# Two units of a recurrence's projection, parted around the score products of an attention head

## The chip, the cores and the metric

The kernel runs on one core of one Trainium2 chip. The metric is the time of one execution in microseconds (us), the median over runs. Engines are named as in the profile: PE is TensorE (matmuls), PEld its weight loads, DVE is VectorE, ACT is ScalarE, POOL is GpSimd, SP issues DMAs.

## What is computed

One inference step of a decoder layer over 1024 prompt tokens and 8 x 4 sample tokens, 1056 in all. The normalised tokens are projected by one weight, whose columns are split into seven parts of four heads with 128 columns each. Parts Q, K and V feed differential attention, parts F (forget gate), G (output gate), RQ (queries) and RI (values) feed a gated recurrence (HGRN2). Cut to what the change touches:

```python
z = h @ w
aq, ak, av, rq, rf, ri, rg = jnp.split(z, SPLITS, axis=-1)
...
s = jnp.where(mask, s + bias, -jnp.inf)
p = jax.nn.softmax(s, axis=-1)
a = p[:, :, 0] - lam * p[:, :, 1]
o = jnp.einsum('bhqk,bkhv->bqhv', a, v)
...
A = jnp.einsum('bhtk,bhsk,bhtsk->bhts', q, kk, dec)
o = jnp.einsum('bhts,bhsv->bhtv', A, v) + jnp.einsum('bhtk,bhkv->bhtv', q * jnp.exp(b), S)
```

Behind it come an output projection and a gated MLP. They are the larger part of the time and are not touched.

## The kernel before, in words

The heads are taken one after the other. For each head the instructions of every engine are written out in a fixed order by hand; an engine works its own queue in that order, and semaphores hold it until another engine has done its part.

A **unit** is the product of one part of one head (128 columns) with a third of the tokens (352 of 1056): eight weight rows (k, 128 inputs each), and for each row three matmuls, high by high, high by low and low by high, because weights and tokens are split into a high and a low half (`split_product`, lines 139 to 146). Its 24 matmuls add up in one of two PSUM banks (`z_ps`, by the unit's number odd or even). A unit waits until the unit two before it has been evicted by ScalarE (`z_free`) and, where it is the first of its part, for its weights; at its end it raises `z_ready`. RI-0, RI-1 and RI-2 are the three units of part RI.

Attention works through eight query tiles of 128 tokens. For tile i:

- TensorE: `scores` (line 690) multiplies the tile's queries with all keys up to it, for both maps, into the bank S. It waits for `e_ready`, raised when ScalarE has finished the exponentials of tile i-1, since these read S.
- VectorE: `maxima` (lines 1468 to 1480) adds the bias, takes the row maxima and gives their negatives.
- ScalarE: `exponentials` (lines 1142 and 1143).
- VectorE: `combine` (lines 1487 to 1499) scales both maps by their sums and subtracts them.
- TensorE: `turn` and `turn_rest` (line 664) transpose the combined weights, tiles 0 to 3 into bank TA and the others into bank TB. ScalarE copies them out (lines 1149 and 1154).
- TensorE: `values` (line 709) multiplies them with V into TB; ScalarE copies the result out (line 1160).

Between these stand the units of the recurrence's parts. The parts of the decayed keys, `kd0` and `kd1`, are transposed through TA and TB too and are copied out by VectorE (lines 1451 and 1456). VectorE's queue also holds the forget gate and its scan (`forget`, `decays`), the decayed keys and queries, and the subtraction that gives the low half of the next weights (`weight_low`, line 1446). TA and TB each have one buffer: a transposition into one waits until what was there has been copied out (`ta_free`, `tb_free`).

After `turn_rest` of tile six TensorE goes on with `recurrence`, which starts with the next head's unit Q-0 (in the last head with the transposes of tile seven instead).

Of the kernel before, what the change touches and what calls it, by code (L numbers as in the profile page):

```python
# [24 lines left out]
KC = D // P  # L25
# [7 lines left out]
PW = TT // NPC  # L33
# [28 lines left out]
def piece(n):  # L62
    return slice(n * PW, (n + 1) * PW)
# [72 lines left out]
    return nc.gpsimd.tensor_tensor(lo, raw, hi.bitcast(F32), ALU.subtract)  # L136


def split_product(nc, out, whi, wlo, hi, lo):

    chunks = hi.shape[1]
    for k in range(chunks):
        nc.tensor.matmul(out, whi[:, k, :], hi[:, k, :], start=(k == 0), stop=False)  # L143
        nc.tensor.matmul(out, whi[:, k, :], lo[:, k, :], start=False, stop=False)  # L144
        last = nc.tensor.matmul(out, wlo[:, k, :], hi[:, k, :], start=False, stop=(k == chunks - 1))  # L145
    return last
# [4 lines left out]
Q_POS, K_POS, V_POS, F_POS, G_POS, RQ_POS, RI_POS = range(PARTS)  # L151
# [34 lines left out]
def rec_use(h, u):  # L186
    return h * REC_PER[u % 2] + u // 2 + 1


def chunk_of(h, pos):  # L190
    return h * PARTS + pos
# [5 lines left out]
def unit_of(h, pos, n):  # L197

    return NPC * n + pos if h == 0 and pos < NPC else NPC * chunk_of(h, pos) + n
# [54 lines left out]
def trunk(nc, io, keep, room, at):  # L254
# [6 lines left out]
    with ExitStack() as ctx:  # L261
# [44 lines left out]
        hh = at("h_hi", [P, KC, TT], HH_AT, F32R)  # L306
        hl = at("h_lo", [P, KC, TT], HL_AT, F32R)
        raw = [at(f"w_raw{s}", [P, KC, P], W2_AT if s == 2 else W_AT + s * D) for s in range(3)]
        whi = [at(f"w_hi{s}", [P, KC, P], W2_AT + D if s == 2 else W_AT + (2 + s) * D, F32R) for s in range(3)]
        wlo = [at(f"w_lo{s}", [P, KC, P], W2_AT + 2 * D if s == 2 else W_AT + (4 + s) * D, F32R) for s in range(3)]  # L310
# [37 lines left out]
        zp = [ps(f"z_ps{b}", [P, 512]) for b in range(2)]  # L348
# [24 lines left out]
        z_ready = sem("z_ready")  # L373
# [57 lines left out]
        with nc.Block() as block:  # L431
# [203 lines left out]
            def _(pe):  # L635
                mm = nc.tensor.matmul
                ident = keep["ident"]

                def unit(h, pos, n):

                    ck, k = chunk_of(h, pos), unit_of(h, pos, n)
                    if n == 0:
                        pe.wait_ge(w_ready, ck + 1)
                    pe.wait_ge(z_free, k - 1)
                    split_product(nc, zp[k % 2][:, 0:PW], whi[ck % 2], wlo[ck % 2], hh[:, :, piece(n)], hl[:, :, piece(n)]).then_inc(z_ready, 1)

                def sums(h, i, n):

# [18 lines left out]
                def in_a(h, name, src, first, end):  # L667
                    if ta_use(h, name) > 1:
                        pe.wait_ge(ta_free, ta_use(h, name) - 1)
                    to_tiles(TA, src, first, end).then_inc(ta_ready, 1)  # L670

                def in_b(h, name, src, first, end):
                    if tb_use(h, name) > 1:
                        pe.wait_ge(tb_free, tb_use(h, name) - 1)
                    to_tiles(TB, src, first, end).then_inc(tb_ready, 1)

                def scores(h, i):
                    if i == 0:
                        pe.wait_ge(qk_normed, 2 * h + 2)
                    else:  # L680
                        pe.wait_ge(e_ready, h * NT + i)
                    if i == 1 and h:
                        for u in (SR_USE + 1, SR_USE + 2):
                            pe.wait_ge(rec_free[u % 2], rec_use(h - 1, u))
                    n = (i + 1) * P
                    for m in range(2):
                        rows = slice(m * HD, (m + 1) * HD)
                        for c in range(0, n, 512):
                            w = min(512, n - c)
                            last = mm(S[:, m, c:c + w], Q[rows, i * P:(i + 1) * P], K[rows, c:c + w], start=True, stop=True)  # L690
                        last.then_inc(s_ready, 1)

                def turn(h, i):

                    if i == 0:
                        pe.wait_ge(a_ready, h * NT + 1)
                    pe.wait_ge(a_ready, h * NT + i + 1)
                    in_a(h, f"a{i}", A[i % 2], 0, min(4, i + 1))

                def turn_rest(h, i):  # L700
                    in_b(h, f"b{i}", A[i % 2], 4, i + 1)

                def values(h, i):
                    pe.wait_ge(ta_free, ta_use(h, f"a{i}"))
                    if i >= 4:
                        pe.wait_ge(tb_free, tb_use(h, f"b{i}"))
                    pe.wait_ge(tb_free, tb_use(h, f"p{i}") - 1)
                    for j in range(i + 1):
                        last = mm(TB[:, 0:P], V[:, j, :], At[i % 2][:, j * P:(j + 1) * P], start=(j == 0), stop=(j == i))
                    last.then_inc(tb_ready, 1)  # L710
# [80 lines left out]
                def outputs(h):  # L791
                    pe.wait_ge(ta_free, ta_use(h, "at"))
                    pe.wait_ge(rec_free[(U_USE + 1) % 2], rec_use(h, U_USE + 1))
                    for half in range(2):
                        u = O_USE + half
                        bank = bank_free(h, u)
                        for j in range(4):
                            t = 4 * half + j
                            out = bank[:, j * P:(j + 1) * P]
                            mm(out, RI[:, t, :], AT[:, t, :], start=True, stop=False)  # L800
                            last = mm(out, ST[:, t, :], QD[:, t * P:(t + 1) * P], start=False, stop=True)
                        last.then_inc(rec_ready[u % 2], 1)
# [8 lines left out]
                def output_squares(h, n):  # L811
                    u = SR_USE + n
                    pe.wait_ge(sqo_ready, 3 * h + 3)
                    bank = bank_free(h, u)
                    mm(bank[:, 0:PW], keep["ones"][:, :], S1[:, piece(n)], start=True, stop=True).then_inc(rec_ready[u % 2], 1)
# [55 lines left out]
                def attention(h):  # L871
                    def v_part(name, first, end):
                        if name == "v0":
                            pe.wait_ge(z_free, unit_of(h, V_POS, 2) + 1)
                        (in_b if name == "v1" else in_a)(h, name, ZV, first, end)

                    def kd_part(name, first, end):
                        if name == "kd0":
                            pe.wait_ge(kd_ready, h + 1)
                        (in_b if name == "kd1" else in_a)(h, name, S2, first, end)  # L880

                    if h == 0:
                        unit(h, F_POS, 0)
                    scores(h, 0)
                    v_part("v0", 0, 4), v_part("v1", 4, 8)
                    if h:
                        outputs(h - 1)
                    if h:
                        unit(h, F_POS, 0)
                    v_part("v2", 8, 9), in_b(h, "k0", K, 0, 4)  # L890
                    if h:
                        output_squares(h - 1, 0), output_squares(h - 1, 1)
                    unit(h, F_POS, 1)
                    if h:
                        output_squares(h - 1, 2)
                    in_a(h, "k1", K, 4, 8), in_b(h, "k2", K, 8, 9)
                    scores(h, 1)
                    unit(h, F_POS, 2)
                    turn(h, 0)
                    unit(h, G_POS, 0)  # L900
                    scores(h, 2)
                    values(h, 0)
                    unit(h, G_POS, 1)
                    turn(h, 1)
                    unit(h, G_POS, 2)
                    scores(h, 3)
                    values(h, 1)
                    unit(h, RQ_POS, 0)
                    turn(h, 2)
                    unit(h, RQ_POS, 1)  # L910
                    scores(h, 4)
                    values(h, 2)
                    unit(h, RQ_POS, 2)
                    turn(h, 3)
                    scores(h, 5)
                    values(h, 3)
                    unit(h, RI_POS, 0)
                    turn(h, 4), turn_rest(h, 4)
                    scores(h, 6)
                    values(h, 4)  # L920
                    unit(h, RI_POS, 1)
                    turn(h, 5), turn_rest(h, 5)
                    scores(h, 7)
                    values(h, 5)
                    kd_part("kd0", 0, 4)
                    unit(h, RI_POS, 2)
                    kd_part("kd1", 4, 8)
                    turn(h, 6), turn_rest(h, 6)

# [2295 lines left out]
```

## Time and profile before

| | |
|---|---|
| runs shown | 1441.97, 1438.89, 1441.30 us; median 1441.3 |
| profiled execution | 1441.33 us, of which the span is 1439.5 us |
| mean granted TensorE clock | 0.986 |
| busy, share of the span | PE 96%, PEld 91%, DVE 71%, ACT 50%, POOL 44% |

The span runs from the first to the last instruction, and what lies around it is 1.8 us. The shares are means over stages with different limits. The four heads take the time from about 78 to 632 us of the span, the rest is output projection and MLP. In the rows below, a timeline row gives start, duration, engine, line, operation, output and inputs, the shape, how many instructions were merged, and in brackets the idle time of the engine just before with what ended it. Matmuls are pipelined: the duration of one reaches into the next, so the step from one start to the next is what it takes of the engine.

### The profile page before, as it was taken

What the parts mean: (1) busy time and instruction counts of PE and PEld (TensorE: products, weight loads), DVE (VectorE), ACT (ScalarE), POOL (GpSimd) and SP (SyncE); (2) the same over time, 40 slices, a digit from 0 to 9 for tenths busy, and PEclk for the clock granted to TensorE, in tenths of its full rate; (3) what the DMA queues carried; (4) which work ended last, traced back from release to release, by engine and by line L of the source; (5) the groups of instructions that cost most, each with busy time, mean ns of one, the idle gap of its engine ahead of it and who ended that gap; (6) DMA issues with size and microseconds to landing.
All of it is one profiled execution on the core that took longest, in us unless ns stands there. A gap on an engine that the chain in (4) does not pass through costs nothing.

```text
span 1439.5 us, 27690 instructions
## 1 busy us (share of the span) xinstructions
PE 1383.7 (96%) x10238; PEld 1309.6 (91%) x10238; DVE 1015.1 (71%) x1738; ACT 713.3 (50%) x1412; POOL 636.1 (44%) x416
## 2 busy tenths in 40 slices
PE   6999999999999998899989999999999999999998
PEld 5888999799889887669989999999999999999998
DVE  6448555855496557856598877778878777896952
ACT  6537554755564555354464444443444444444452
POOL 0000300030004002222149999999999975464840
PEclk9999999999999999999998999999999999999999
DMA  9221113110311032745411344334323448976862
GB/s 288 94 74 31 30 32 104 30 45 17 105 45 31 25 97 66 233 145 178 120 51 48 116 133 133 128 109 133 100 82 114 133 148 283 334 209 205 251 197 75
DMA packets 175126, 171.61 MB, mean 119 GB/s; under 512 B 9399, under 2 KB 145084, under 8 KB 175036
## 3 DMA queue, kind: packets, MB, share of 16 engines
q1 hardware_dynamic: 173790, 169.61, 37.4%
q8 instruction: 57, 0.93, 0.3%
q10 hardware_dynamic: 1246, 0.79, 0.2%
q14 instruction: 33, 0.27, 0.1%
HBM read 125.98 MB, written 44.39 MB: 118 GB/s over the span
## 4 chain that ended last, share of the span: by engine, by line
PE 47%; DVE 5%; DMA 2%; issue 1%; SPq 0%; ACT 0%; ACTq 0%; DVEq 0%
PE f_up L2389 8%; PE f_up L2391 8%; PE f_up L2390 8%; PE f_gp L2391 6%; PE f_gp L2389 6%; PE f_gp L2390 6%; DMA f_stage<-a_d 1%; PE f_dn L2389 1%; PE f_dn L2390 1%; PE f_dn L2391 1%; DMA f_ksum<-w_down 0%; DVE f_act L2991 0%; DMA a_d<-f_u 0%; DVE f_t2f L2870 0%; DVE f_t L2887 0%
## 5 line engine op out<-in xcount | busy, mean ns | idle before, releaser
L143 PE MATMUL z_ps<-h_hi,w_hi 128*128 128x352 f32 x600 | 203.0, 338 | 0.0
L145 PE MATMUL z_ps<-h_hi,w_lo 128*128 128x352 f32 x600 | 195.2, 325 | 0.0
L144 PE MATMUL z_ps<-h_lo,w_hi 128*128 128x352 f32 x600 | 194.8, 325 | 0.0
L2356 POOL TENSOR_TENSOR f_qlo<-f_raw,f_qhi 128x512 fp32r<-128x512 f32 x88 | 158.1, 1806 | 40.4 <-ACT f_qhi L2650 23.0
L2360 POOL TENSOR_TENSOR f_bring<-f_braw,f_bring 128x512 fp32r<-128x512 f32 x77 | 111.5, 1455 | 97.9 <-ACT f_bring L2681 97.7
L601 POOL TENSOR_TENSOR room<-room 128x1056 f32<-128x1056 f32 x4 | 9.7, 2436 | 311.7 <-ACT room L1269 311.7
L2356 POOL TENSOR_TENSOR f_qlo<-f_sum,f_qhi 128x512 fp32r<-128x512 f32 x66 | 120.9, 1845 | 13.0 <-ACT f_qhi L2650 13.0
L2991 DVE TENSOR_TENSOR f_act<-f_stage,f_act 128x264 fp32r<-128x264 f32 x132 | 94.7, 739 | 40.6 <-ACT f_act L2694 40.6
L143 PEld LDWEIGHTS z_ps<-h_hi,w_hi 128*128 128x128 f32 x600 | 114.7, 191 | 1.8 <-issue 1.3
L144 PEld LDWEIGHTS z_ps<-h_lo,w_hi 128*128 128x128 f32 x600 | 115.2, 192 | 0.3
L145 PEld LDWEIGHTS z_ps<-h_hi,w_lo 128*128 128x128 f32 x600 | 114.6, 191 | 0.0
L589 POOL TENSOR_TENSOR room<-room 128x512 f32<-128x512 f32 (+1 forms) x28 | 30.2, 1079 | 172.2 <-DVE room L1499 104.8
L2694 ACT ACTIVATE f_act<-f_stage 128x264 fp32r<-128x264 f32 x132 | 54.8, 421 | 97.2 <-PE f_gp L2391 36.1
L1113 ACT ACTIVATE room<-z_ps 128x352 f32<-128x352 f32 x81 | 37.2, 459 | 126.7 <-PE z_ps L145 117.7
L2650 ACT ACTIVATE f_qhi<-f_raw 128x512 fp32r<-128x512 f32 x88 | 54.8, 625 | 84.3 <-PE f_up L2391 44.3
L2389 PE MATMUL f_gp<-f_act,f_bring 128*128 128x264 f32 x231 | 66.2, 286 | 1.3 <-DVE f_act L2991 1.3
L2389 PE MATMUL f_up<-f_act,f_bring 128*128 128x264 f32 x231 | 65.7, 284 | 0.0
L2390 PE MATMUL f_gp<-f_act,f_bring 128*128 128x264 f32 x231 | 65.6, 284 | 0.0
L2391 PE MATMUL f_gp<-f_act,f_bring 128*128 128x264 f32 x231 | 65.6, 284 | 0.0
L2390 PE MATMUL f_up<-f_act,f_bring 128*128 128x264 f32 x231 | 65.5, 284 | 0.0
L2391 PE MATMUL f_up<-f_act,f_bring 128*128 128x264 f32 x231 | 65.4, 283 | 0.0
L2650 ACT ACTIVATE f_qhi<-f_sum 128x512 fp32r<-128x512 f32 x66 | 41.2, 627 | 38.3 <-PE f_up L2391 34.6
(470 smaller groups left out, 5007.0 us busy)
## 6 DMA issues: line engine op xcount, KB each, us to landing
f_stage<-a_d SPq DMA_DIRECT2D x132, 132.0 KB, 3.1
w_raw<-w_in SPq DMA_DIRECT2D x28, 512.0 KB, 3.9
a_d<-f_u SPq DMA_DIRECT2D x11, 1056.0 KB, 9.1
f_raw<-w_gate SPq DMA_DIRECT2D x22, 512.0 KB, 5.8
f_raw<-w_up SPq DMA_DIRECT2D x22, 512.0 KB, 5.0
f_braw<-w_down SPq DMA_DIRECT2D x44, 256.0 KB, 3.8
f_ksum<-w_down SPq DMA_DIRECT2D x33, 256.0 KB, 3.2
s_d<-f_ksum SPq DMA_DIRECT2D x11, 768.0 KB
```

The costliest lines, as they stand in the source:

```text
L143: nc.tensor.matmul(out, whi[:, k, :], hi[:, k, :], start=(k == 0), stop=False)
L144: nc.tensor.matmul(out, whi[:, k, :], lo[:, k, :], start=False, stop=False)
L145: last = nc.tensor.matmul(out, wlo[:, k, :], hi[:, k, :], start=False, stop=(k == chunks - 1))
L1113: return a(dst[:, piece(n)], bank_of(k)[:, 0:PW], ACT.Copy)
L2356: tt(qlo[i][:, :, :], source(b, i), qhi[i][:, :, :].bitcast(F32), ALU.subtract).then_inc(aw_ready, 1)
L2360: tt(ring[q % SLOTS][:, 1, :, :], braw[q % 8][:, :, :], ring[q % SLOTS][:, 0, :, :].bitcast(F32), ALU.subtract).then_inc(aw_ready, 1)
L2389: mm(out, wh, xh, start=first, stop=False, skip_group_check=goes_on)
L2390: mm(out, wh, xl, start=False, stop=False, skip_group_check=goes_on)
L2391: return mm(out, wl, xh, start=False, stop=last, skip_group_check=goes_on)
L2650: a(qhi[i][:, :, :], source(b, i), ACT.Copy).then_inc(ah_ready, 1)
L2694: a(acts[s % 8][:, 0, :], src, ACT.Copy).then_inc(th_ready, 1)
L2991: v.tensor_tensor(acts[s % 8][:, 1, :], src, acts[s % 8][:, 0, :].bitcast(F32), ALU.subtract).then_inc(tl_ready, 1)
```

## The change

`split_product` gets a part of the weight rows as an argument. `unit` is divided into `unit_begin`, which waits for weights and bank and multiplies the first rows, and `unit_end`, which multiplies the others and raises `z_ready`. In each head two rows of RI-1 (6 matmuls of 24) then stand in front of the scores of tile six, and three rows of RI-2 (9 of 24) in front of the scores of tile seven; the other rows stand where the whole unit stood. Every other unit is begun and ended in one go.

```diff
-def split_product(nc, out, whi, wlo, hi, lo):
+def split_product(nc, out, whi, wlo, hi, lo, part=slice(0, KC)):
 
     chunks = hi.shape[1]
-    for k in range(chunks):
+    for k in range(chunks)[part]:
...
-                def unit(h, pos, n):
+                def unit_begin(h, pos, n, end):
 
                     ck, k = chunk_of(h, pos), unit_of(h, pos, n)
                     if n == 0:
                         pe.wait_ge(w_ready, ck + 1)
                     pe.wait_ge(z_free, k - 1)
-                    split_product(nc, zp[k % 2][:, 0:PW], whi[ck % 2], wlo[ck % 2], hh[:, :, piece(n)], hl[:, :, piece(n)]).then_inc(z_ready, 1)
+                    split_product(nc, zp[k % 2][:, 0:PW], whi[ck % 2], wlo[ck % 2], hh[:, :, piece(n)], hl[:, :, piece(n)], slice(0, end))
+
+                def unit_end(h, pos, n, first):
+                    ck, k = chunk_of(h, pos), unit_of(h, pos, n)
+                    split_product(nc, zp[k % 2][:, 0:PW], whi[ck % 2], wlo[ck % 2], hh[:, :, piece(n)], hl[:, :, piece(n)], slice(first, KC)).then_inc(z_ready, 1)
+
+                def unit(h, pos, n):
+                    unit_begin(h, pos, n, 1), unit_end(h, pos, n, 1)
...
                     turn(h, 4), turn_rest(h, 4)
+                    unit_begin(h, RI_POS, 1, 2)
                     scores(h, 6)
                     values(h, 4)
-                    unit(h, RI_POS, 1)
+                    unit_end(h, RI_POS, 1, 2)
                     turn(h, 5), turn_rest(h, 5)
+                    unit_begin(h, RI_POS, 2, 3)
                     scores(h, 7)
                     values(h, 5)
                     kd_part("kd0", 0, 4)
-                    unit(h, RI_POS, 2)
+                    unit_end(h, RI_POS, 2, 3)
                     kd_part("kd1", 4, 8)
                     turn(h, 6), turn_rest(h, 6)
```

## Rows read from the trace of the kernel before

**Rows 1.** The page, part 1: busy time, share of the span, instructions.

```profile
PE 1383.7 (96%) x10238; PEld 1309.6 (91%) x10238; DVE 1015.1 (71%) x1738; ACT 713.3 (50%) x1412; POOL 636.1 (44%) x416
```

**Rows 2.** The chain that ended last, its first piece: start, length, what.

```profile
632.91 3.42 PE f_gp L2427 x6
```

**Rows 3.** The waits of PE: us in total, times, longest.

```profile
PE S L690 <- ACT room L1143: 7.5, 8, 1.2
```

**Rows 4.** PE's timeline, head 1, from tile four's transposes to the next head's unit.

```profile
268.86 0.27 PE L664 MATMUL TB<-ident,room 128*128 128x128 f32 x1
269.86 1.78 PE L690 MATMUL S<-room 64*128 64x512 f32 x8 [0.72 <-ACT room L1143]
271.57 1.38 PE L709 MATMUL TB<-room 128*128 128x128 f32 x10
272.71 0.41 PE L143 MATMUL z_ps<-h_hi,w_hi 128*128 128x352 f32 x1
272.95 0.32 PE L144 MATMUL z_ps<-h_lo,w_hi 128*128 128x352 f32 x1
...
276.61 0.60 PE L664 MATMUL TA<-ident,room 128*128 128x128 f32 x4
277.04 0.38 PE L664 MATMUL TB<-ident,room 128*128 128x128 f32 x2
278.58 1.99 PE L690 MATMUL S<-room 64*128 64x512 f32 x8 [1.15 <-ACT room L1143]
280.75 1.57 PE L709 MATMUL TB<-room 128*128 128x128 f32 x12 [0.18 <-ACT room L1154]
...
282.58 0.41 PE L143 MATMUL z_ps<-h_hi,w_hi 128*128 128x352 f32 x1
...
286.53 0.60 PE L664 MATMUL TB<-ident,room 128*128 128x128 f32 x4
...
288.07 0.55 PE L664 MATMUL TB<-ident,room 128*128 128x128 f32 x3 [0.51 <-DVE room L1456]
288.38 0.41 PE L143 MATMUL z_ps<-h_hi,w_hi 128*128 128x352 f32 x1
```

**Rows 5.** Stretch, length, busy PE, PEld, DVE, ACT, POOL, PE clock, DMA, GB/s.

```profile
256.95:288.00 31.05, 28.55 (x183) 24.45 (x183) 30.13 (x67) 21.43 (x51) 0.68 (x1) 1.00 0.13 35
```

**Rows 6.** DVE's timeline, head 1: maxima six, combine six, maxima seven, copies kd0, kd1.

```profile
272.46 0.69 DVE L1475 TENSOR_TENSOR room<-S,bias_room 128x512 f32<-128x512 f32 x1
...
278.56 0.16 DVE L1487 TENSOR_TENSOR lt<-ls 128x2 f32<-128x2 f32 x1 [0.15 <-ACT room L1143]
...
282.03 0.68 DVE L1475 TENSOR_TENSOR room<-S,bias_room 128x512 f32<-128x512 f32 x1
...
285.60 0.68 DVE L1451 COPY room<-TA 128x512 f32<-128x512 f32 x1
...
287.33 0.68 DVE L1456 COPY room<-TB 128x512 f32<-128x512 f32 x1
```

**Rows 7.** ACT's timeline, head 1: evictions of RQ-2 and RI-0, end of exponentials six.

```profile
265.02 0.45 ACT L1113 ACTIVATE room<-z_ps 128x352 f32<-128x352 f32 x1
...
269.71 0.45 ACT L1113 ACTIVATE room<-z_ps 128x352 f32<-128x352 f32 x1
...
278.33 0.19 ACT L1143 ACTIVATION_READ_ACCUMULATOR room<-room,negm 128x1 f32 x1
```

**Rows 8.** PE's timeline, last head: the transposes of tile seven.

```profile
568.06 0.74 PE L664 MATMUL TA<-ident,room 128*128 128x128 f32 x4 [2.79 <-DVE room L1499]
```

**Rows 9.** DVE's timeline, last head: start of combine seven.

```profile
565.42 0.16 DVE L1487 TENSOR_TENSOR lt<-ls 128x2 f32<-128x2 f32 x1 [0.74 <-ACT room L1143]
```

**Rows 10.** Stretches, columns as in rows 5: three with different granted clocks.

```profile
334.95:340.43 5.48, 5.48 (x26) 5.48 (x26) 3.63 (x5) 4.37 (x6) 0.00 (x0) 0.69 0.00 0
568.60:571.80 3.20, 3.20 (x18) 3.20 (x16) 0.00 (x0) 0.60 (x1) 3.20 (x6) 0.50 0.79 233
288.60:292.00 3.40, 3.40 (x24) 3.40 (x23) 2.49 (x5) 1.20 (x3) 0.65 (x1) 1.00 0.53 156
```

## The prediction

> **What bounds the kernel now.** I read the page first, then the chain and the list of TensorE's waits, then the timelines of three engines over one head. TensorE is busy for 96% of the span [rows 1], and the chain that ended last starts at 632.91 us, behind the whole attention part [rows 2], so it says nothing of the place that is changed. There the waits are the better view: TensorE stood idle before score products 8 times, 7.5 us in all, until ScalarE's exponentials (line 1143) were done [rows 3]. Eight is four heads times tiles six and seven: in head 1 the pair is 0.72 and 1.15 us [rows 4], and four such pairs are the 7.5 us. This is the idle time into which the moved matmuls go.
>
> The question is what ends it. The scores of tile i wait for the exponentials of tile i-1. These wait for VectorE's maxima, and VectorE is the one to look at: from the scores of tile four to 288.00 it is busy for 30.13 of 31.05 us, TensorE for 28.55 [rows 5]. It takes up the maxima of tile six at 272.46 and of tile seven at 282.03 with no wait in front, so the scores lay ready, and its one wait among the rows is 0.15 us for ScalarE [rows 6]. VectorE works its queue down, and TensorE follows it. For TensorE the stretch ends at 288.07, with the second part of tile six's transposes: 0.51 us idle, released by VectorE's copy L1456 [rows 4], which empties the bank TB. From 288.38 on TensorE runs the next head's first unit. What counts is thus whether 288.07 moves.
>
> **The change, part by part.** Matmul count, weight loads, DMAs and semaphore increments stay as they are; six matmuls of the unit RI-1 move ahead of scores six and nine of RI-2 ahead of scores seven. One steady matmul takes (276.61 - 272.95) / 23 = 0.159 us, the first of a unit 272.95 - 272.71 = 0.24 us [rows 4], so a second start costs 0.24 - 0.16 = 0.08 us. No row shows a unit interrupted; bounds are 0 (weights loaded ahead) and 0.24 us (a whole first matmul more). I take 0.08, since a parted unit follows transposes or other matmuls just as a whole one does. Eight more starts are 0.6 us of TensorE, and by the walk below they lie in idle time.
>
> New waits: the first part of RI-1 waits for the eviction of RQ-2, which ScalarE began at 265.02, and that of RI-2 for the eviction of RI-0, begun at 269.71 [rows 7]; each takes 0.45 us. TensorE comes to them at 269.0 and 276.5. Neither costs anything, and the scores, values and transposes queued behind them are not held.
>
> Head 1 with the change, from 268.86 (durations from [rows 4]):
> - Transposing one tile takes (277.04 - 276.61) / 4 = 0.11 us, so RI-1's six matmuls start at 268.97 and take 0.24 + 5 x 0.159 = 1.04 us, to 270.01. Scores six start 0.15 us later than 269.86 and, at 1.71 us, are through at 271.72. Cover: VectorE takes them up only at 272.46 [rows 6], 0.74 us later. If that cover were gone, tile six's exponentials would be late by the 0.15 us.
> - Values four take 1.14 us. The 18 matmuls left of RI-1 start at 272.86 and take 0.24 + 17 x 0.159 = 2.94 us, to 275.80: 0.81 us earlier than 276.61.
> - Tile five's transposes take 0.43 + 0.22 us, to 276.45; RI-2's nine take 0.24 + 8 x 0.159 = 1.51 us, to 277.96.
> - Scores seven wait for exponentials six, whose last instruction starts at 278.33 and takes 0.19 us [rows 7]. It came through VectorE's maxima six and has not moved. Scores seven start at 278.58 as before. What was gained stands idle here for 0.62 us.
> - Values five start at 280.75 and RI-2 resumes at 282.58, both as before. Its 15 matmuls take 0.24 + 14 x 0.159 = 2.47 us, to 285.05, 1.48 us earlier than 286.53.
> - The transposes kd1 end at 285.49. Tile six's first transposes need bank TA, which VectorE's copy of kd0 empties at 285.60 + 0.68 = 286.28: 0.8 us of new idle. The second part needs TB, which the copy of kd1 empties at 287.33 + 0.68 = 288.01 [rows 6]. That copy stands in VectorE's queue behind maxima seven, the copy of kd0 and a weight subtraction, back to back from 282.03. So the transposes start at 288.07 again, after 1.3 us idle.
>
> The sum for head 1 is 0.0 us: the idle time of 0.72 and 1.15 us comes back as 0.6, 0.8 and 1.3 us at later places, less what stood at 288.07 already. Heads 0 and 2 run the same code. In the last head VectorE has no weight subtraction, so those transposes do come earlier, but behind them TensorE waits 2.79 us for combine seven [rows 8], and VectorE starts that when ScalarE's exponentials let it, at 565.42 after 0.74 us idle [rows 9]. That is 0.0 again: a larger wait takes the gain. The sample's key loads, issued after the last unit, start some 1.5 us earlier there; bounds are 0 and -1.5 us. I take 0, as TensorE's next wait is the one for VectorE, not for a load.
>
> Sum over four heads: 0.0 us. The profiled execution took 1441.33 us with its span of 1439.5, the median of the three runs is 1441.3, so no correction is made: **1441.3 us**.
>
> **Rivals.** (a) *The clock, on the other side.* Idle time that was spread over several places is gathered into the 2.6 us before 288.07, broken only by narrow transposes. TensorE's granted clock does fall in this kernel: after the wait of 2.79 us in the last head [rows 8] it stood at 0.50 of full speed, 1.2 instead of 2.4 GHz, for 3.2 us, and a unit that began at 334.95, after four-column matmuls, took 5.48 us at a mean clock of 0.69 [rows 10]. Against 276.61 - 272.71 = 3.90 us [rows 4] that is 1.58 us more. The place is the first unit of the next head, at 288.38, in heads 0 to 2; today it keeps the full clock, 1.00 over 288.60 to 292.00 [rows 10], with 0.51 us idle before. It decides whether 2.1 us of idle time (0.8 and 1.3) in front of that unit act like the 2.79 us or like today's 0.51. A drop in one head gives 1442.9 us, in two 1444.5, in three 1446.0. For it: the idle time just there grows fourfold. Against: transposes still run in between, and the drops shown came after quieter places. One drop I hold possible (it is within "same"), two or more less so. The Trainium skill, TensorE: Matmul & The Clock Gate, part 1, says that the throttled rate is the default and that only activity lifts it; by that rule the regrouping alone could cost all three drops. Today's trace agrees that the engine is slow after idling, without showing this mix.
>
> (b) *TensorE's queue is the bound after all.* Then the whole 7.5 us less eight restarts of 0.08 us is won: 1434.4 us. For it speaks the 96% of busy time. Against it: VectorE never waits for scores six or seven, and 288.07 hangs on VectorE's copy [rows 6].
>
> (c) *The overshoot is passed on*: the change does not only fill idle time but holds the score products up. It needs restarts far above 0.24 us; if scores six and seven both came 0.5 us beyond their slack, four heads cost 4.0 us: 1445.3 us.
>
> **How the numbers follow.** About 0.2%, or 2.9 us, is what a measurement of this kernel can tell from no change. The forecast, with no drop of the clock or with one, has 0.78; two or more drops 0.12; (c) 0.03; (b) 0.07, in which I also put drops of today that are lost. So faster 0.07, same 0.78, slower 0.12 + 0.03 = 0.15. The range runs from the lowest of the three runs before, 1438.9, which also takes in the earlier loads, up to two drops, 1444.5; what lies outside is (b), three drops and most of (c).
>
> **What would show it.** Right: the idle time before scores six gone, that before scores seven near 0.6 us; new idle time, near 0.8 and 1.3 us, before the two transposes of tile six, released by VectorE's copies; VectorE's timeline from scores four to the copy of kd1 as long as before. Wrong: the time from scores four to the next head's first unit shorter by over 0.5 us (then (b)); that unit at a clock below 1.00 in two heads (then (a)); waits of VectorE before maxima six or seven (then (c)).

## The result, and the profile after

Over 20 runs of each the changed kernel took 1444.18 us against 1441.08 for the kernel before: a ratio of 1.0023, with a 95% interval of 1.0016 to 1.0030. By that ratio it is 3.3 us slower (2.3 to 4.3); the medians differ by 3.1. The forecast was no change; the time lies within the range, 1438.9 to 1444.5, at its upper end.

First the stretch that the prediction walked through: TensorE's (PE) timeline of head 1 after the change, which answers to [rows 4]. The new functions push line numbers up by 7 for TensorE's helpers and 9 for VectorE: 690 is now 697, 664 is 671, 1451 and 1456 are 1460 and 1465.

```profile
268.40 0.27 PE L671 MATMUL TB<-ident,room 128*128 128x128 f32 x1
268.42 0.41 PE L143 MATMUL z_ps<-h_hi,w_hi 128*128 128x352 f32 x1
...
269.56 1.78 PE L697 MATMUL S<-room 64*128 64x512 f32 x8
...
278.09 1.99 PE L697 MATMUL S<-room 64*128 64x512 f32 x8 [0.45 <-ACT room L1152]
280.27 1.58 PE L716 MATMUL TB<-room 128*128 128x128 f32 x12 [0.18 <-ACT room L1163]
...
284.57 0.60 PE L671 MATMUL TB<-ident,room 128*128 128x128 f32 x4
285.95 0.63 PE L671 MATMUL TA<-ident,room 128*128 128x128 f32 x4 [0.78 <-DVE room L1460]
287.59 0.78 PE L671 MATMUL TB<-ident,room 128*128 128x128 f32 x3 [1.02 <-DVE room L1465]
288.02 0.64 PE L143 MATMUL z_ps<-h_hi,w_hi 128*128 128x352 f32 x1
288.46 0.49 PE L144 MATMUL z_ps<-h_lo,w_hi 128*128 128x352 f32 x1
```

This execution runs 0.49 us ahead of the other one here. With that added, scores seven start at 278.58, kd1 at 285.06, tile six's transposes at 286.44 and 288.08; the forecast was 278.58, 285.05, 286.28 (the end of the copy that frees bank TA; the start comes 0.06 us behind it, as at 288.07) and 288.07. The wait of 0.72 us before scores six is gone, that before scores seven is less than half, and the two new waits are there, 0.78 and 1.02 us, each ended by one of VectorE's copies. The moved matmuls filled idle time, and it came back later, as forecast. What the walk did not have stands in the last two rows: the next head's first unit steps by 0.29 us (288.46 to the following matmul at 288.75) in place of 0.159.

The stretches from scores four to the sample's next matmuls behind the state updates, heads 0, 1 and 2, show what that costs. First the kernel before, then the changed one, then the first unit of the next head alone in the changed one; columns as in [rows 5].

```profile
116.56:180.37 63.81, 60.56 (x407) 54.63 (x407) 46.05 (x94) 39.15 (x82) 15.41 (x16) 1.00 0.13 36
255.48:319.30 63.82, 60.66 (x408) 54.75 (x407) 46.03 (x94) 39.18 (x82) 15.41 (x16) 1.00 0.13 36
394.46:458.27 63.81, 60.62 (x407) 54.70 (x407) 46.05 (x94) 39.15 (x82) 15.40 (x16) 1.00 0.13 36
```

```profile
117.17:181.00 63.83, 60.74 (x408) 54.59 (x407) 46.07 (x94) 39.19 (x82) 15.43 (x16) 1.00 0.13 36
254.99:320.48 65.49, 62.44 (x407) 56.27 (x407) 46.07 (x94) 39.16 (x82) 15.41 (x16) 0.97 0.13 35
394.52:459.93 65.41, 62.35 (x408) 56.20 (x407) 46.07 (x94) 39.18 (x82) 15.41 (x16) 0.97 0.12 34
...
150.08:153.98 3.90, 3.90 (x28) 3.88 (x26) 2.48 (x5) 1.42 (x5) 0.93 (x1) 1.00 0.47 134
288.02:293.50 5.48, 5.48 (x27) 5.46 (x26) 2.49 (x5) 1.30 (x4) 2.63 (x4) 0.71 0.35 100
427.43:432.91 5.48, 5.48 (x27) 5.46 (x26) 2.49 (x5) 1.42 (x5) 2.51 (x4) 0.69 0.33 96
```

Head 0 kept the full clock and takes 63.83 us, 0.02 more than before: the walk's zero. In heads 1 and 2 the clock fell to its lower level, 1.2 GHz, as the unit began (a mean of 0.71 and 0.69 over the unit), and the stretch is 1.67 and 1.60 us longer; VectorE's busy time is the same to 0.04 us. The unit takes 5.48 us in each, as the one in [rows 10] does.

The last head has a second loss, which no rival named. First one step of VectorE and GpSimd's clearing in the kernel before, then, in the changed one, TensorE's scores seven, the steps of VectorE, the clearing, and the wait that answers to [rows 8]:

```profile
562.28 0.22 DVE L1480 TENSOR_SCALAR farb<-mx,far 128x2 f32<-128x2 f32 x1
...
563.57 0.95 POOL L628 MEMSET s_QZ<- 128x1024 f32 x1 [29.14 <-PE z_ps L145]
```

```profile
557.06 1.99 PE L697 MATMUL S<-room 64*128 64x512 f32 x8 [0.45 <-ACT room L1152]
...
563.88 0.86 DVE L1488 TENSOR_SCALAR negm<-mx 128x2 f32<-128x2 f32 x1
563.95 0.79 DVE L1489 TENSOR_SCALAR farb<-mx,far 128x2 f32<-128x2 f32 x1
...
563.76 0.95 POOL L628 MEMSET s_QZ<- 128x1024 f32 x1 [27.67 <-PE z_ps L145]
...
570.31 1.11 PE L671 MATMUL TA<-ident,room 128*128 128x128 f32 x4 [4.34 <-DVE room L1508]
```

The last two steps of maxima seven write two values per row. They took 0.86 and 0.79 us, where the same steps take 0.17 and 0.22 us in the other heads, and ended as GpSimd's clearing ended (563.76 + 0.95 = 564.71). The clearing waits for the last unit; counted from the start of scores seven it comes 1.49 us earlier than before (6.70 us behind it in place of 8.19), and so it falls on these two steps. Exponentials seven wait for them. From scores seven to tile seven's transposes it is 13.25 us (557.06 to 570.31), against 12.68 in the kernel before (555.38 to 568.06 [rows 8]): 0.57 us more, where the walk had 0.0.

The profiled execution itself took 1441.85 us, only 0.5 more than the one before: in it the drop at 334.95 [rows 10] and its like in head 0 did not occur. Such drops come and go: the traces used here show them in none to three heads of an execution. The runs' median, not this one span, is the result.

### The profile page after: what moved, and what is told of

Its sections match the earlier page's. It is cut to its first block, busy times and chain, and to the rows that moved or that the text cites. A ratio compares the mean times of both kernels' runs of the same rounds, so it can differ in the third digit from the quotient of the medians.

```text
span 1440.1 us, 27690 instructions
## 1 busy us (share of the span) xinstructions
PE 1385.6 (96%) x10238; PEld 1309.6 (91%) x10238; DVE 1010.9 (70%) x1738; ACT 712.8 (49%) x1412; POOL 642.2 (45%) x416
## 4 chain that ended last, share of the span: by engine, by line
PE 47%; DVE 5%; DMA 2%; issue 1%; SPq 0%; ACT 0%; ACTq 0%; DVEq 0%
PE f_up L2398 8%; PE f_up L2400 8%; PE f_up L2399 8%; PE f_gp L2400 6%; PE f_gp L2398 6%; PE f_gp L2399 6%; PE f_dn L2398 1%; DMA f_stage<-a_d 1%; PE f_dn L2399 1%; PE f_dn L2400 1%; DVE f_act L3000 0%; DMA f_ksum<-w_down 0%; DMA a_d<-f_u 0%; DVE f_t2f L2879 0%; DVE f_t L2896 0%
## 5 line engine op out<-in xcount | busy, mean ns | idle before, releaser
L2365 POOL TENSOR_TENSOR f_qlo<-f_raw,f_qhi 128x512 fp32r<-128x512 f32 x88 | 153.7, 1758 | 38.1 <-ACT f_qhi L2659 20.8
L2369 POOL TENSOR_TENSOR f_bring<-f_braw,f_bring 128x512 fp32r<-128x512 f32 x77 | 115.1, 1504 | 94.4 <-ACT f_bring L2690 94.2
L2365 POOL TENSOR_TENSOR f_qlo<-f_sum,f_qhi 128x512 fp32r<-128x512 f32 x66 | 130.6, 1992 | 11.0 <-ACT f_qhi L2659 11.0
```

Of the source, the lines that this page charges most:

```text
L2365: tt(qlo[i][:, :, :], source(b, i), qhi[i][:, :, :].bitcast(F32), ALU.subtract).then_inc(aw_ready, 1)
L2369: tt(ring[q % SLOTS][:, 1, :, :], braw[q % 8][:, :, :], ring[q % SLOTS][:, 0, :, :].bitcast(F32), ALU.subtract).then_inc(aw_ready, 1)
```

## The experiments

All times are medians against runs of the kernel before on the same chip.

**1. Fillers in the new idle time.** Heads 0 to 2; the matmuls' result is cleared by the next unit.

```diff
                     kd_part("kd1", 4, 8)
-                    turn(h, 6), turn_rest(h, 6)
+                    filler(h, 3)
+                    turn(h, 6)
+                    filler(h, 5)
+                    turn_rest(h, 6)
```

> The changed kernel with eight filler matmuls per head (heads 0 to 2) in the new idle time: three in front of tile six's first transposes, five in front of its second ones. They go to the bank of the next head's first unit, whose own first matmul clears it, so no result changes. Theory 1 (the clock): the extra 3.1 us are a lower granted clock in the next head's first unit after gathered idle time, plus some 0.6 us in the last head, where the clearing of a GpSimd tile now runs beside VectorE's last steps of maxima seven. Then the first units run at a clock of 1.00 in all three heads, and the time is within 1.5 us of the kernel before (ratio 0.9993 to 1.0010). Theory 2 (the parting itself: more starts, score products held up): eight matmuls more in a full queue cost up to 1 us a head, and the time stays at the changed kernel's 1.0023 or above, up to 1.004.

Measured: 1440.33 us against 1440.98, ratio 0.9993 (0.9985 to 1.0002). TensorE's timeline of head 1, and the three first units:

```profile
286.46 0.73 PE L659 MATMUL z_ps<-h_hi,w_hi 128*128 128x352 f32 x3
287.49 0.63 PE L678 MATMUL TA<-ident,room 128*128 128x128 f32 x4 [0.29 <-DVE room L1470]
287.87 1.06 PE L659 MATMUL z_ps<-h_hi,w_hi 128*128 128x352 f32 x5
289.12 0.55 PE L678 MATMUL TB<-ident,room 128*128 128x128 f32 x3 [0.20 <-DVE room L1475]
```

```profile
150.44:154.30 3.86, 3.86 (x27) 3.86 (x26) 2.49 (x5) 1.43 (x5) 0.88 (x1) 1.00 0.46 136
289.43:293.40 3.97, 3.97 (x28) 3.95 (x27) 2.49 (x5) 1.43 (x5) 1.00 (x1) 1.00 0.48 138
428.36:432.30 3.94, 3.94 (x27) 3.93 (x26) 2.48 (x5) 1.43 (x5) 0.97 (x1) 1.00 0.45 133
```

The waits shrank to 0.29 and 0.20 us, the clock stayed full in all three heads, and 24 matmuls more made the kernel faster than the changed one. That excludes theory 2: were the parting itself the cost, or were TensorE's queue the bound, more matmuls could only add. The clock is the larger part of the loss. In the last head, which has no fillers, this execution still has the long steps and the wait of 4.34 us; the 0.57 us that they cost there do not show in its time, which by its interval is at most 0.3 us above the kernel before.

**2. Only the later parting.** RI-1 whole, RI-2 as changed.

```diff
-                    unit_begin(h, RI_POS, 1, 2)
                     scores(h, 6)
                     values(h, 4)
-                    unit_end(h, RI_POS, 1, 2)
+                    unit(h, RI_POS, 1)
```

> Only unit RI-2 is parted (three rows in front of scores seven), RI-1 is whole. The idle time before tile six's two transposes stays near 0.8 and 1.0 us, as in the changed kernel. Theory 1: the clock still falls in the next head's first unit in one or more of three heads, and the last head still loses some 0.6 us: ratio 1.0015 to 1.003. Theory 2: one of two partings is left, so about half of the loss: 1.0008 to 1.0015, at a full clock.

Measured: 1442.73 us, ratio 1.0015 (1.0005 to 1.0024). The waits before tile six's transposes are 0.74 to 0.78 and 1.01 to 1.02 us as in the changed kernel, one of three first units ran at a clock of 0.69 (5.44 us), the last head's wait is 4.34 us again. The unit, in head 1:

```profile
289.46:294.90 5.44, 5.44 (x27) 5.44 (x25) 2.49 (x5) 1.42 (x5) 2.47 (x4) 0.69 0.35 101
```

The ratio alone would fit half a loss as well; the trace shows both causes as in the changed kernel.

**3. Only the earlier parting.** RI-2 whole, RI-1 as changed.

```diff
-                    unit_begin(h, RI_POS, 2, 3)
                     scores(h, 7)
...
-                    unit_end(h, RI_POS, 2, 3)
+                    unit(h, RI_POS, 2)
```

> Only unit RI-1 is parted (two rows in front of scores six), RI-2 is whole. The idle time gathers before scores seven, near 2 us, and tile six's second transposes wait about 0.5 us as before. Theory 1: the next head's first unit keeps the full clock and the last head's clearing runs when it ran before, so the time is that of the kernel before (0.9995 to 1.0007), unless the clock falls at scores seven instead, which the trace would show and which has VectorE's slack of about 1.2 us as cover. Theory 2: half of the loss, 1.0008 to 1.0015.

Measured: 1443.35 us, ratio 1.0019 (1.0010 to 1.0029). The time I expected was wrong, the exception I had named came true. Scores seven, all four heads, then the row of the third:

```profile
139.88:142.05 2.17, 1.99 (x9) 0.73 (x9) 2.06 (x5) 2.02 (x4) 0.00 (x0) 1.00 0.00 0
278.89:281.06 2.17, 1.99 (x8) 0.73 (x9) 2.06 (x5) 2.03 (x4) 0.00 (x0) 1.00 0.01 4
417.97:421.14 3.17, 3.17 (x8) 0.95 (x8) 3.06 (x6) 2.03 (x4) 0.00 (x0) 0.59 0.00 0
558.12:561.50 3.38, 3.38 (x8) 1.02 (x9) 3.27 (x6) 2.03 (x4) 0.00 (x0) 0.56 0.00 0
```

```profile
417.97 3.25 PE L697 MATMUL S<-room 64*128 64x512 f32 x8 [1.96 <-ACT room L1151]
...
428.62 0.55 PE L671 MATMUL TB<-ident,room 128*128 128x128 f32 x3 [0.35 <-DVE room L1464]
```

With RI-1 shorter and nothing put in front of scores seven, TensorE waits 1.96 us there, and in two of four heads the clock fell at that place. From scores seven to tile six's second transposes it is 428.62 - 417.97 = 10.65 us, against 288.07 - 278.58 = 9.49 [rows 4]. I had counted VectorE's slack as cover for the scores; but the low clock also takes values five and part of RI-2, behind which the copy of kd1 waits. The first units, where the changed kernel loses, kept the full clock. So in this trace the drop went where the idle time was gathered.

**4. The clearing later.**

```diff
                         pool.wait_ge(z_ready, NPC * NCK)
+                        pool.wait_ge(tb_free, tb_use(h, "kd1"))
                         nc.gpsimd.memset(QZ[:, :, :, :], 0.0).then_inc(qz_clear, 1)
```

> The changed kernel, but GpSimd's clearing in the last head also waits until VectorE has copied out the last part of the decayed keys. Theory 1: VectorE's last two small steps of maxima seven in the last head take 0.2 us again in place of 0.86 and 0.79, TensorE's wait for tile seven's weights there falls from 4.34 to about 3.8 us, and the time is 0.6 us under the changed kernel's, ratio about 1.0019; the clock still falls in the first units. If the long steps have another cause than the clearing, they stay.

Measured: 1442.31 us, ratio 1.0012 (1.0003 to 1.0021). The last head on VectorE, GpSimd and TensorE:

```profile
564.01 0.17 DVE L1489 TENSOR_SCALAR negm<-mx 128x2 f32<-128x2 f32 x1
564.08 0.22 DVE L1490 TENSOR_SCALAR farb<-mx,far 128x2 f32<-128x2 f32 x1
...
565.62 0.95 POOL L629 MEMSET s_QZ<- 128x1024 f32 x1 [29.36 <-DVE room L1466]
...
569.87 0.66 PE L672 MATMUL TA<-ident,room 128*128 128x128 f32 x4 [3.77 <-DVE room L1509]
```

The two steps take 0.17 and 0.22 us again, and TensorE's wait is 0.57 us shorter (4.34 - 3.77). From scores seven to tile seven's transposes it is 12.68 us (557.19 to 569.87), as in the kernel before. The cause in the last head is shown by these rows. Its worth in the whole time is not: the ratio's fall is as large as expected or larger, but its interval overlaps with the changed kernel's, and with the fillers the late clearing brought nothing that the times show (1.0005 in experiment 5, 0.9993 without it in experiment 1). One of three first units still ran at 0.69.

**5. Both causes away**: the fillers of 1 with the late clearing of 4.

> Both suspected causes taken away at once: the changed kernel with the filler matmuls of the first experiment and with the late clearing of the fourth. Theory (clock in the next head's first unit, clearing beside VectorE's small steps in the last head, nothing else): nothing of the loss is left, and the parting itself gains nothing, since VectorE's queue sets the end: ratio 0.9985 to 1.0005. If a third cause were at work, the ratio would stay above 1.0005; if the parting did gain, it would fall below 0.998.

Measured: 1441.34 us against 1440.26, ratio 1.0005 (0.9996 to 1.0014). The time is that of the kernel before within the interval, which reaches to 2 us: no third cause is seen, and the parting itself brings nothing that shows either.

**6. VectorE relieved.** The changed kernel with the late clearing, and the subtraction that stands before the copy of kd1 on GpSimd.

```diff
                     from_a(h, "kd0", KDT, 0, 4)
-                    if h + 1 < H:
-                        weight_low(chunk_of(h + 1, Q_POS))
                     from_b(h, "kd1", KDT, 4, 8)
...
                 def attention(h):
                     gated(h)
+                    if h + 1 < H:
+                        ck = chunk_of(h + 1, Q_POS)
+                        s = slot_of(ck)
+                        pool.wait_ge(whi_ready, ck + 1)
+                        tt(wlo[s][:, :, :], raw[s][:, :, :], whi[s][:, :, :].bitcast(F32), ALU.subtract).then_inc(w_ready, 1)
```

> The changed kernel with the late clearing, and with the subtraction for the next head's first weights (1.2 us, between VectorE's copies of the two parts of decayed keys) moved from VectorE to GpSimd, which is idle there. Theory (VectorE's queue sets the end): the second transposes of tile six start about 1.1 us earlier in heads 0 to 2, the idle time before them falls under 0.2 us, so the clock falls less often, and the time goes 2 to 4 us below the kernel before: ratio 0.997 to 0.9985. If VectorE's queue did not set the end, the ratio would be that of the changed kernel with late clearing, about 1.001. GpSimd beside VectorE may slow some of VectorE's steps, as it did in the last head.

Measured: 1437.62 us against 1440.26, ratio 0.9978 (0.9969 to 0.9987). It is faster than both kernels. GpSimd's step and TensorE's timeline in head 1:

```profile
272.10 2.40 POOL L609 TENSOR_TENSOR w_lo<-w_raw,w_hi 128x1024 fp32r<-128x1024 f32 x1 [15.16 <-ACT w_hi L1120]
...
285.73 0.63 PE L677 MATMUL TA<-ident,room 128*128 128x128 f32 x4 [0.75 <-DVE room L1466]
286.23 0.55 PE L677 MATMUL TB<-ident,room 128*128 128x128 f32 x3
286.54 0.41 PE L143 MATMUL z_ps<-h_hi,w_hi 128*128 128x352 f32 x1
```

The second transposes follow the first without a wait, and the first unit starts 286.54 - 277.87 = 8.67 us after scores seven (277.87 in this trace), against 288.38 - 278.58 = 9.80 [rows 4]: 1.13 us earlier. The three first units kept the full clock in this execution.

**7. The decayed keys on GpSimd too.**

```diff
-                    decayed_keys(h)
                     maxima(h, 7)
...
+                    pool.wait_ge(ek_ready, h + 1)
+                    tt(S2, S2, KK, ALU.mult).then_inc(kd_ready, 1)
                     pool.wait_ge(a_ready, (h + 1) * NT)
```

The late clearing of the last head stands behind this product here.

> As the last one, and the product that gives the decayed keys (1.25 us before maxima seven on VectorE) is on GpSimd too. Theory: maxima seven start about 1.1 us earlier, the exponentials and the weights of tile seven too, also in the last head: ratio 0.994 to 0.997. If GpSimd is late with the decayed keys (about 2.4 us for that size), their transposes wait and the gain is the last one's or less.

Measured: 1440.97 us, ratio 1.0006 (0.9997 to 1.0015): the gain is gone, but not for the reason I had named. VectorE and GpSimd in head 1:

```profile
279.34 3.21 DVE L1516 SCALAR_TENSOR_TENSOR room<-room,c 128x896 f32<-128x896 f32 x1
282.47 0.68 DVE L1492 TENSOR_TENSOR room<-S,bias_room 128x512 f32<-128x512 f32 x1
...
279.18 2.42 POOL L614 TENSOR_TENSOR room<-room 128x1056 f32<-128x1056 f32 x1 [4.45 <-ACT room L1303]
```

The last step of combine six, 1.15 us with VectorE alone, took 3.21 us beside GpSimd's product, and maxima seven start 4.35 us after scores seven (278.12 in this trace) in place of 3.46 in the changed kernel. Tile six's transposes and the first unit come 0.88 us later than in experiment 6, and most of its 1.13 us is lost.

**8. Another drop of the clock**: the kernel before, with the four-column matmuls of the sample's outputs put between the rows of a V unit.

```diff
-                    sample_outputs(h)
-                    unit(g, V_POS, 1)
+                    sample_outputs(h, lambda s: unit_rows(g, V_POS, 1, s, s + 1))
+                    unit_rows(g, V_POS, 1, KC - 1, KC)
```

> The kernel before, where the four-column matmuls of the sample's outputs stand together in front of the next head's second V unit; here that unit's weight rows stand between them, one row of three matmuls behind each sample's. No work is added. Theory (the clock falls behind stretches in which TensorE does little, idle or with narrow matmuls): the drop that follows these matmuls in about two of three heads is gone, 1.5 us each: ratio 0.997 to 0.999. If narrow matmuls had nothing to do with it, the drops stay and the ratio is 1.0 or, with seven more starts of a unit in each head, up to 1.0015.

Measured: 1460.12 us against 1440.26, ratio 1.0131 (1.0113 to 1.0148). I had left out who waits for the sample's outputs: ScalarE's copy of them stands in front of two exponentials and the logarithms on which TensorE's next sums wait. The stretch of the outputs, the one behind, and the sums, in head 1:

```profile
339.32:345.20 5.88, 5.88 (x41) 5.61 (x40) 0.54 (x2) 0.53 (x2) 0.00 (x0) 1.00 0.00 0
345.20:348.77 3.57, 0.03 (x2) 0.03 (x1) 2.92 (x5) 3.54 (x5) 0.00 (x0) 0.83 0.00 0
...
348.77 1.51 PE L667 MATMUL S<-room,blk 128*128 128x352 f32 x2 [3.54 <-ACT room L1140]
```

The clock did stay full through the mixed stretch, but TensorE then waited 3.54 us for ScalarE, and it fell there. The run says nothing on whether the drop behind these matmuls can be had back for nothing.

**9. The faster version without the parting**: experiment 6 with RI-1 and RI-2 whole.

```diff
-                    unit_begin(h, RI_POS, 2, 3)
                     scores(h, 7)
...
-                    unit_end(h, RI_POS, 2, 3)
+                    unit(h, RI_POS, 2)
```

> The kernel before (both units whole) with the subtraction for the next head's first weights on GpSimd and the late clearing: the faster version without the parting. Theory (TensorE's queue and VectorE's queue both count once the subtraction is gone): the transposes of the decayed keys' second part end where they ended before, so the second transposes of tile six come only some 0.3 us earlier in heads 0 to 2: 1 us in all, ratio 0.9985 to 1.000. If the parting were worth nothing even then, the ratio would be that of the faster version, 0.9978, or below.

Measured: 1440.25 us against 1441.11, ratio 0.9997 (0.9984 to 1.0011). TensorE in head 1, then VectorE's copy of kd1:

```profile
278.25 1.99 PE L703 MATMUL S<-room 64*128 64x512 f32 x8 [1.09 <-ACT room L1156]
...
287.59 0.55 PE L677 MATMUL TB<-ident,room 128*128 128x128 f32 x3 [0.35 <-DVE room L1469]
...
286.84 0.69 DVE L1469 COPY room<-TB 128x512 f32<-128x512 f32 x1 [0.89 <-PE TB L677]
```

Tile six's second transposes come 9.34 us after scores seven, against 9.49 before and 8.36 in experiment 6: 0.15 us earlier in place of 1.13. VectorE now stands idle for 0.89 us until TensorE has transposed kd1. The intervals of the two ratios touch (experiment 6 reaches 0.9987), but with these rows both edits are needed for the gain: the parting puts kd1's transposes early, and only with the subtraction off VectorE's queue does the copy behind them come early too.

## Why the prediction was wrong

**Where TensorE's time goes: right.** Waits moved and were not won, and every start of head 1 came within 0.1 us. Only the balance of idle times mixed two measures: 0.6, 0.8 and 1.3 us are counted by steps, the 0.72, 1.15 and 0.51 us of [rows 4] by the profile, from the modelled end of a matmul. By the profile it is 2.38 us before and 0.45 + 0.78 + 1.02 = 2.25 after, and the two restarts of 0.08 us each are about the rest. Head 0 without a drop is 0.02 us from zero, experiment 5 is at 1.0005, and relieving VectorE's queue (experiment 6) turned the same parting into a gain. The rival that TensorE's queue is the bound (1434.4 us) is out, and so is the overshoot: scores six came 0.19 us later (269.56 + 0.49 against 269.86) and VectorE never waited for them.

**The step that failed: "One drop I hold possible (it is within 'same'), two or more less so."** The mechanism, place and price of that rival were right: the first unit of the next head, 1.58 us forecast, 1.60 and 1.67 measured. Its chance was too low. In the three traces with the full gap (the changed kernel, experiments 2 and 4) four of nine such units ran at the lower clock, in the two with fillers none of six. Four ninths of three heads at 1.6 us are 2.1 us in the mean of executions: I weighed drops per execution as single events against a bound of 2.9 us, where a loss that comes now and then shifts the median by about its mean. Rows 8 and 10 spoke for it: behind 2.79 us of idle time the clock had fallen, and the 2.1 us were nearer to that than to 0.51.

The mean granted clock of each execution, listed with the runs, says the same for more than nine units. It is 0.9840 over the 20 runs of the changed kernel and over the 11 of experiment 4, against 0.9864 over the 34 of the kernel before that stand beside it and 0.9865 over the 11 of experiment 1 (standard errors 0.0003 to 0.0006). A unit of 5.48 us at 0.70 lowers the mean by 5.48 x 0.30 / 1440 = 0.0011, so 0.0024 is about two such drops more in an execution. Some of that can lie in the last head's longer wait, where it costs nothing. Experiment 5, with fillers too, has 0.9855 against 0.9866, so a part may be left there. Open is also whether a drop in a first unit makes the one behind the sample's matmuls rarer: in seven traces (the two kernels, experiments 1 to 5) it came in one of four heads with the former and in 11 of 17 without.

**The second step: the last head's "0.0 again".** The prediction listed TensorE's and SP's gains from the earlier last unit and left out GpSimd, whose queue waits for that unit too. Its clearing came earlier and fell on VectorE's last two steps before exponentials seven: 0.57 us, in each of the three traces with the early clearing (the changed kernel, experiments 1 and 2), and gone in experiment 4. With 2.1 us for the clock that makes 2.7 us, inside the measured 2.3 to 4.3; whether the rest to 3.3 is more drops than these few traces show, as the mean clocks suggest, or chance stays open.

On the rule of the Trainium skill (TensorE: Matmul & The Clock Gate, part 1), that only activity lifts the throttled rate: here the runs agree. Fillers of no use to the result took the drop away in all six first units traced, and moving the idle time to scores seven moved the drop there in two of four heads.

## What to carry to other kernels

Before filling an idle gap of one engine, follow the queue that ends it: if another engine's queue sets the end, the gap only moves. A gap that moves is not neutral: gathered in one place it can lower TensorE's clock, and whatever is triggered by work that now ends earlier, on every engine, may run beside something that it disturbs. The gain came when the queue that sets the end was shortened as well.

## What the runs showed of the hardware

GpSimd's clearing, which reads nothing, held up VectorE's small steps of one input in SBUF (0.17 to 0.86 us), and GpSimd's product held up VectorE's step of two inputs in SBUF (1.15 to 3.21 us: most of its own 2.42 more). GpSimd's subtraction of experiment 6 (272.10 to 274.50 in head 1) ran beside the two reductions of maxima six, one from PSUM and one from SBUF: they took 1.48 and 0.69 us, as in the other kernels. The Trainium skill, SBUF — State Buffer, "Who interferes with whom", says that a port pair is shared by the two engines, is held for a whole instruction and blocks the other, for VectorE's fast single-input modes and for two inputs against a GpSimd instruction that reads. The product and the reductions agree with it; the small steps do if they ran in such a mode, which no row shows. So in this kernel work could go to GpSimd beside VectorE's reductions, not beside its steps of two inputs in SBUF nor beside the small steps of one input.
